# A fused layer on one core: the opening of the first up-projection, and where running sums of squares live

### Which function is being tuned?

```python
def rms_norm(x, g):
    y = x * lax.rsqrt(jnp.mean(x * x, axis=-1, keepdims=True) + EPS)
    return y * g

h = x + 0.5 * swiglu(rms_norm(x, ffn1_norm), ffn1_w_gate, ffn1_w_up, ffn1_w_down)
u = rms_norm(h, mix_norm)
...
```

### Which lines change?

- The eight chunks of x are loaded from ScalarE's DMA queue. SyncE's queue loads the vectors, slab 0, then, after chunk 1 of x has landed, slab 1 and the constants, and after chunk 5 slabs 2 and 3.
- The first two tiles are computed by one routine: per chunk w_hi u_hi and w_hi u_lo of tile 0, with w_hi u_hi of tile 1 beside chunks 4 to 7; then w_lo u_hi of tile 0, w_hi u_lo and w_lo u_hi of tile 1. GpSimd starts its first subtraction once four chunks of u_lo are there.
- The first norm's factor is found per token: four one-column matmuls, a root of 128 x 4, and a matmul that spreads it over the partitions, placed in the fourth tile; the sums stand after the third tile and no longer after the second.
- In all the norms that share one helper the running sum lies in PSUM (aux bank 3); only the last addition writes ssum in SBUF. Copies of p move from aux banks 2 and 3 to 1 and 2.

```diff
-        SPREAD = [1, 3, 4]
+        TAIL_APART = 0
+        SPREAD = [0, 1, 3, 4]
...
-            load(0, A["w_up1"][0])
             sp.dma_start(cols[:, :], A["vectors"]).then_inc(vec_loaded, 16)
-            for c in range(KD):
-                sp.dma_start(h[:, c, :], A["xT"][c]).then_inc(x_loaded[c], 16)
-                if c == 3:
-                    load(1, A["w_up1"][1])
+            load(0, A["w_up1"][0])
+            sp.wait_ge(x_loaded[1], 16)
+            load(1, A["w_up1"][1])
+            sp.dma_start(consts[:, :], A["consts"]).then_inc(consts_loaded, 16)
+            sp.wait_ge(x_loaded[5], 16)
             for n in range(2, RING):
                 load(n, A["w_up1"][n])
-            sp.dma_start(consts[:, :], A["consts"]).then_inc(consts_loaded, 16)
...
+            pool.wait_ge(u_ready, 4)
             lo_run(0, at("down1"))
...
+            for c in range(KD):
+                act.dma_start(h[:, c, :], A["xT"][c]).then_inc(x_loaded[c], 16)
             split_slabs(1)
...
                 act.activation(u_hi[:, c, :], h[:, c, :], ACT.Copy, scale=col("ffn1_norm", c)).then_inc(u_hi_ready, 1)
-            split_slabs(2)
+                if c == 1:
+                    split_slabs(2)
             for c in range(KD):
                 norm_chunk(0, c, None)
-                if c in (3, 7):
+                if c in (1, 4):
                     split_slabs(3 + c // 4)
             act.wait_ge(consts_set, 3)
-            root(0)
+            root_tok(1)
...
-            def add_squares(total, e, first):
+            def add_squares(e, first, last):
                 if first:
-                    dve.tensor_copy(total[:, :], sq[:, e % 2, :]).then_inc(sq_added, 1)
+                    dve.tensor_copy(aux[:, 3, :], sq[:, e % 2, :]).then_inc(sq_added, 1)
                 else:
                     dve.wait_ge(sq_added, e)
-                    dve.tensor_tensor(total[:, :], total[:, :], sq[:, e % 2, :], ALU.add).then_inc(sq_added, 1)
+                    dve.tensor_tensor(ssum[:, :] if last else aux[:, 3, :], aux[:, 3, :], sq[:, e % 2, :], ALU.add).then_inc(sq_added, 1)
...
-            rstd_of_norm(1, 1)
+            dve.wait_ge(consts_loaded, 16)
+            rstd_by_token(1, 1, 0)
             ffn_up(0, "up1")
...
+            def first_tiles():
+
+                def high(t, c):
+                    pe.matmul(acc[:, t, :], w_hi[:, t, blk(c)], u_hi[:, c, :], start=c == 0, stop=False)
+
+                def low_x(t, c):
+                    pe.matmul(acc[:, t, :], w_hi[:, t, blk(c)], u_lo[:, c, :], start=False, stop=False)
+
+                def low_w(t, c):
+                    return pe.matmul(acc[:, t, :], w_lo[:, t, blk(c)], u_hi[:, c, :], start=False, stop=c == KD - 1)
+
+                pe.wait_ge(hi_ready, 1)
+                for c in range(KD):
+                    pe.wait_ge(u_hi_ready, c + 1)
+                    high(0, c)
+                    pe.wait_ge(u_ready, c + 1)
+                    low_x(0, c)
+                    if c == 4:
+                        pe.wait_ge(hi_ready, 2)
+                    if c >= 4:
+                        high(1, 2 * (c - 4))
+                        high(1, 2 * (c - 4) + 1)
+                slabs_ready(0)
+                for c in range(KD):
+                    last = low_w(0, c)
+                last.then_inc(tile_done, 1)
+                for c in range(KD):
+                    low_x(1, c)
+                slabs_ready(1)
+                for c in range(KD):
+                    last = low_w(1, c)
+                last.then_inc(tile_done, 1)
+
             def ffn_up(k, name):
 
                 n0, t0 = plan.first[name]
-                for j in range(RING):
-                    fm_tile(t0 + j, [(n0 + j, b) for b in range(KD)], u_hi, u_lo, (lambda c: (u_ready, KD * k + c + 1)) if j == 0 else None)
-                    if j == (1 if k == 0 else 0):
+                if k == 0:
+                    first_tiles()
+                for j in range(2 if k == 0 else 0, RING):
+                    fm_tile(t0 + j, [(n0 + j, b) for b in range(KD)], u_hi, u_lo, (lambda c: (u_ready, KD * k + c + 1)) if j == 0 else None,
+                            (lambda: spread(0)) if k == 0 and j == 3 else None)
+                    if j == (2 if k == 0 else 0):
                         sums(k)
```

More of the change, by code:

```diff
@@ L467, in load_down @@
                                      w[i * 4 + j // DOWN_SLABS][:, at:at + width]).then_inc(raw_loaded[(n0 + j) % RING], 16)
+            sp.dma_start(cols[:, :], A["vectors"]).then_inc(vec_loaded, 16)
             load(0, A["w_up1"][0])
-            sp.dma_start(cols[:, :], A["vectors"]).then_inc(vec_loaded, 16)
-            for c in range(KD):
-                sp.dma_start(h[:, c, :], A["xT"][c]).then_inc(x_loaded[c], 16)
-                if c == 3:
-                    load(1, A["w_up1"][1])
+            sp.wait_ge(x_loaded[1], 16)
+            load(1, A["w_up1"][1])
+            sp.dma_start(consts[:, :], A["consts"]).then_inc(consts_loaded, 16)
+            sp.wait_ge(x_loaded[5], 16)
             for n in range(2, RING):
                 load(n, A["w_up1"][n])
-            sp.dma_start(consts[:, :], A["consts"]).then_inc(consts_loaded, 16)
             load_up("up1", A["w_up1"], RING)
@@ L728, in ffn_down @@
                             act.activation(p_hi[:, c, :], p_raw[:, c, :], ACT.Copy).then_inc(p_split, 1)
-                            act.activation(aux[:, 2 + c, :], p_raw[:, c, :], ACT.Copy).then_inc(plain_copied, 1)
+                            act.activation(aux[:, 1 + c, :], p_raw[:, c, :], ACT.Copy).then_inc(plain_copied, 1)
                     if m == KD - 1:
@@ L939, in norm_chunk @@
                 dve.wait_ge(sq_ready, e + 1)
-                add_squares(ssum, e, c == 0)
+                add_squares(e, c == 0, e + 1 == SQ[k + 1] - TAIL_APART * (k == 6))
             def u_lo_chunk(k, c, gain):
@@ L1251, in _ @@
                 dve.wait_ge(plain_copied, c + 1)
-                dve.tensor_tensor(p_lo[:, c, :], aux[:, 2 + c, :], p_hi[:, c, :].bitcast(F32), ALU.subtract).then_inc(hid_ready, 1)
+                dve.tensor_tensor(p_lo[:, c, :], aux[:, 1 + c, :], p_hi[:, c, :].bitcast(F32), ALU.subtract).then_inc(hid_ready, 1)
             rstd_by_token(8, 4, 3)
@@ L1322, in _ @@
             link(dve.memset(keep[:, 0:S:CHUNK], 0.0))
-            dve.wait_ge(rstd_spread, 3)
+            dve.wait_ge(rstd_spread, SPREAD.index(4) + 1)
             link(dve.tensor_copy(rstd[:, :], aux[:, 1, :]))
```

### What does the profiler show before the change?

How to read it: one execution, slowest core, us unless ns; L and a number is a source line. 1 busy time by engine, 2 the same in 40 slices (tenths; PEclk the granted TensorE clock), 3 DMA queues, 4 the chain that set the end, 5 groups by cost and what they waited for, 6 DMA issues and landing times.

```text
span 1946.7 us, 23227 instructions
## 1 busy us (share of the span) xinstructions
PE 1875.2 (96%) x8500; PEld 1502.0 (77%) x8500; DVE 864.0 (44%) x1267; ACT 705.0 (36%) x939; POOL 843.8 (43%) x391
## 2 busy tenths in 40 slices
PE   7999999998889899999999999999999999999996
PEld 6888888786777556878888888876887888888885
DVE  6222245215777744434322222246665465555323
ACT  6434322322222343234434422234424344444221
POOL 4444444484556511444444444443333344444441
PEclk9999999998999899999999999999999999999998
DMA  4332333242221211222332333232221222333331
GB/s 167 108 100 94 95 106 90 95 144 72 82 82 59 83 37 48 92 96 87 97 102 92 98 90 98 92 99 77 77 76 55 89 96 97 97 97 94 97 89 43
DMA packets 52528, 174.53 MB, mean 90 GB/s; under 512 B 6368, under 2 KB 6752, under 8 KB 52464
## 3 DMA queue, kind: packets, MB, share of 16 engines
q1 hardware_dynamic: 52288, 173.37, 28.0%
q10 hardware_dynamic: 176, 0.30, 0.1%
HBM read 166.56 MB, written 2.10 MB: 87 GB/s over the span
## 4 chain that ended last, share of the span: by engine, by line
PE 88%; DVE 6%; ACT 2%; issue 1%; POOL 1%; DMA 1%; SPq 0%; DVEq 0%; ACTq 0%; POOLq 0%
PE acc L1451 26%; PE acc L1453 26%; PE acc L1452 26%; PE acc L1505 1%; PE acc L1507 1%; PE acc L1506 1%; PE acc L1646 1%; PE aux L1622 1%; PE aux L1603 1%; ACT w_hi L621 1%; DVE y_sq L961 1%; PE aux L1584 0%; POOL w_lo L544 0%; PE acc L1732 0%; PE acc L1727 0%
## 5 line engine op out<-in xcount | busy, mean ns | idle before, releaser
L544 POOL TENSOR_TENSOR w_lo<-w_raw,w_hi 128x1024 fp32r<-128x1024 f32 (+1 forms) x317 | 755.2, 2385 | 1056.1 <-ACT w_hi L621 1056.0
L1451 PE MATMUL acc<-u_hi,w_lo 128*128 128x512 f32 x1592 | 632.1, 397 | 12.4 <-DVE u_lo L944 8.6
L1452 PE MATMUL acc<-u_lo,w_hi 128*128 128x512 f32 x1592 | 624.7, 392 | 0.0
L1453 PE MATMUL acc<-u_hi,w_hi 128*128 128x512 f32 x1592 | 624.5, 392 | 0.0
L621 ACT ACTIVATE w_hi<-w_raw 128x1024 fp32r<-128x1024 f32 (+1 forms) x317 | 326.7, 1034 | 591.8 <-PE acc L1453 531.1
L1451 PEld LDWEIGHTS acc<-u_hi,w_lo 128*128 128x128 f32 x1592 | 301.2, 189 | 88.3 <-issue 17.7
L1453 PEld LDWEIGHTS acc<-u_hi,w_hi 128*128 128x128 f32 x1592 | 300.7, 189 | 65.2
L1452 PEld LDWEIGHTS acc<-u_lo,w_hi 128*128 128x128 f32 x1592 | 301.1, 189 | 64.2 <-issue 2.0
L1451 PE MATMUL acc<-hid_hi,w_lo 128*128 128x512 f32 x528 | 208.0, 394 | 0.0
L1453 PE MATMUL acc<-hid_hi,w_hi 128*128 128x512 f32 x528 | 207.0, 392 | 0.0
L1452 PE MATMUL acc<-hid_lo,w_hi 128*128 128x512 f32 x528 | 204.9, 388 | 0.0
(11 more groups left out here) (275 smaller groups left out, 2054.5 us busy)
## 6 DMA issues: line engine op xcount, KB each, us to landing
w_raw<-in_w_up SPq DMA_DIRECT2D x132, 512.0 KB, 3.4
w_raw<-in_w_mix SPq DMA_DIRECT2D x69, 512.0 KB, 3.6
w_raw<-in_w_down SPq DMA_DIRECT2D x48, 512.0 KB, 3.5
w_raw<-in_w_gla SPq DMA_DIRECT2D x32, 512.0 KB, 3.4
w_raw<-in_w_down SPq DMA_DIRECT2D x24, 384.0 KB, 3.1
w_raw<-in_w_ple SPq DMA_DIRECT2D x10, 512.0 KB, 3.5
tmp<-tmp SPq DMA_DIRECT2D x36, 64.0 KB, 2.0
h<-in_xT SPq DMA_DIRECT2D x8, 256.0 KB, 6.2
```

The source lines that it names most:

```text
L544: pool.tensor_tensor(w_lo[:, slot, 0:width], w_raw[:, slot, 0:width], w_hi[:, slot, 0:width].bitcast(F32), ALU.subtract).then_inc(lo_ready, 1)
L1451: pe.matmul(o, w_lo[:, slot, columns], x_hi, start=first, stop=False)
L1452: pe.matmul(o, w_hi[:, slot, columns], x_lo, start=False, stop=False)
L1453: return pe.matmul(o, w_hi[:, slot, columns], x_hi, start=False, stop=last)
```

### What were the times without the change?

| | before |
|---|---|
| median of 3 runs | 1949.44 us (1946.76 to 1953.8) |
| the profiled execution: time, span | 1948.5 us, 1946.7 us |
| TensorE matmuls busy | 1875.2 us (96%) |
| VectorE busy | 864.0 us (44%) |
| ScalarE busy | 705.0 us (36%) |
| GpSimd busy | 843.8 us (43%) |
| chain that ended last, TensorE's share | 88% |

### What was predicted before the run?

The matmuls were taken to bound the kernel nearly everywhere (1875.2 of 1946.7 us busy). Gains of 3.4 us less 2.9 us given back left a net gain of 0.5 us: 1949.0 us forecast, between 1945.0 and 1953.0.

### What happened to the run time?

The kernel needs nearly the same time, 0.34% more.

The changed kernel takes 1957.0 us, median of 7 runs (1952.91 to 1961.91), against 1949.44 us (1946.76 to 1953.8, 7 runs) before. The ratio is 1.0034, 95% interval 1.0019 to 1.005: slower by some 6.6 us by the ratio (7.56 us between the medians), where no change was forecast.

What follows compares the result with a forecast made beforehand.

Steps and rivals of the forecast that it cites:

- one block of 2.34 us by GpSimd: In the opening, GpSimd's subtractions fall among u_lo 5 to 8; one 2.34 us block, 1 us counted on the path.
- ScalarE waits for slab 1 after two chunks: In the opening, after eight transfers and two chunks of x, ScalarE waits for slab 1; named without its own cost.
- the rival: Opening: u_lo 5 to 8 each meet a subtraction, 48 matmuls stay slow, 6 us more, 1955 us; slower 0.06.
- The wait for the first sum of squares: In the first 37 us, TensorE's 2.4 us wait goes because the sums now follow the third tile: 2.4 us gained.
- the matmul that spreads the factor: In the first norm, the added spread matmul costs about 0.9 us, estimated from four tile matmuls at 0.22 us.
- waiting for slab 4: After the third tile, slab 4 comes about 13 us after its start, where the work takes 12: 1 us lost.
- the running sums of the later norms in PSUM: In every later norm, additions only move to PSUM, off the matmuls' path: counted as zero.
- The earlier first matmul: At the kernel's start, the first matmul no longer waits for w_lo, nor x behind weights: 1 us gained.

### Why was the prediction wrong?

**The main cause.** The change lets GpSimd make its first w_lo (the low part of a slab of weights) after the fourth chunk of u_lo (the low part of x), just when VectorE makes the other four. In the changed kernel a u_lo that takes 0.75 us alone took up to 2.87 us, and three of them took turns with three subtractions of 2.57 to 2.81 us; the third tile, the first after the two that the change rewrites, began at 32.72 us instead of 25.66. With GpSimd held until the eighth u_lo, and nothing else altered, no u_lo of the opening took over 0.752 us, the third tile began at 26.09 us, and the time went from a ratio of 1.0034 to 1.0007 (0.9998 to 1.0016) of the kernel before. The second, smaller cause is ScalarE's place for rounding slab 1 of the weights: moved behind all chunks of x, with nothing else altered, it brought the third tile to 27.20 us and the ratio to 1.0023 (1.0014 to 1.0032). With both moved the third tile began at 21.90 us and the kernel took 1948.57 us, 0.999 (0.9981 to 0.9998) of before; counted from there, the first cause alone costs 5.30 us at the third tile and the second alone 4.19.

**The step that failed first.** I counted one block of 2.34 us by GpSimd and 1 us of it on the path. The profile before showed one collision, of one u_lo with one subtraction, because only one slab had been rounded by then. In the changed kernel three slabs were: slab 0 and slab 1 had been rounded, and ScalarE rounded slab 2 at 17.22 us, while u_lo were still being made. Every end of a subtraction let one u_lo through and every end of a u_lo let the next subtraction in, so they met as often as the shorter queue was long: three subtractions held three u_lo, here and in the run with slab 1 alone moved. TensorE's waits for these u_lo were 0.34, 1.05 and 1.56 us, 2.95 us in all, and the slower matmuls that came with them cost more than that (the paragraph on the clock).

**The step that I left without a price.** I wrote that ScalarE waits for slab 1 after two chunks, and put nothing in the sum for it. The transfer of slab 1 began only once chunk 1 of x had landed, and took 5.31 us (6.21 to 11.52 us) among the other chunks; ScalarE stood 3.22 us and TensorE 2.99 us. ScalarE's wait held up all that stood behind it, here the six u_hi (the high part of x): with slab 1 moved behind them, all eight were made between 6.92 and 11.92 us without a break.

**The clock, which I had only in the rival.** In the changed kernel the granted clock fell to 0.50, the 1.2 GHz level, at 24 to 28 us, after a stretch in which TensorE had been busy 5.86 of 8.80 us. The last 24 matmuls of the first two tiles took 32.72 - 25.16 = 7.56 us; with GpSimd held they took 26.09 - 20.65 = 5.44 us at a clock of 1.00. So 2.1 us of the loss are pace and not waiting, in these 24 alone. Over the whole opening, from its first matmul to the third tile, TensorE took 24.86 us with 5.94 of waits for u_hi and u_lo, and 17.89 us with 3.01 when GpSimd was held: of 7.0 us between the two, 2.9 are waiting and 4.0 slower matmuls, the restarts after the waits among them. No run separates the two: a run that takes the waits away keeps the clock as well.

**What held.** The wait for the first sum of squares did go. With the loads, splits and first two tiles put back as they were, and the new norm kept (its factor found per token, its sums after the third tile, running sums in PSUM), the third tile began 3.03 us earlier than before. I had 2.4 us, for the wait alone; the sum's own matmuls had moved behind that tile as well. The place of the sums is not the only thing that ends the wait: with the running sum in PSUM no addition was held by GpSimd, and the last one ended at 21.85 us instead of 25.05, ahead of the third tile at 22.63. No run has one without the other. By the fifth tile 1.91 us were given back, where I had 1.9: 0.9 for the matmul that spreads the factor, and 1 us of waiting for slab 4. That wait did not come: in the changed kernel w_lo of slab 4 was ready at 45.58 us, and TensorE, after a wait of 0.31 us for the first eviction, went on at 45.92. In its place stood the sums' own matmuls, 38.16 to 38.97 us, so that the two totals agree by luck. Net, the new norm gained 1.12 us by the fifth tile and 0.76 by the second norm, and the time does not show it: 0.9998 (0.999 to 1.0007) of before. I priced the running sums of the later norms in PSUM at zero, and this run is in line with that, though it cannot tell them from the rest of the new norm.

The earlier first matmul gave 0.69 us where I had 1 us. x came sooner, but slab 0, now asked for at 1.21 us beside x and no longer at 0.75 ahead of it, landed at 6.02 us instead of 4.35. ScalarE, which issued eight transfers in 3.83 us and then loaded its table for 1.28 us, was free only at 5.89; it rounded slab 0 at 6.04 us instead of 4.38.

**The rival.** The way to slower that I named, u_lo 5 to 8 each meeting a subtraction and the first 48 matmuls at the slow pace, 1955 us, is near to what happened, with three meetings instead of four. That its time is so close to the 1957.0 us measured is in part luck: its 6 us were all pace, while the runs show waits for u_lo, pace, and the wait for slab 1, which it did not have. I gave slower by over 0.3% a chance of 0.06. The profile before had already shown a u_lo blocked by a single subtraction, and the diff places the start of the subtractions among the u_lo; that should have earned it far more.

### What carries over to other kernels?

When two engines block each other, count the instructions that will be queued on both sides at that moment, not the one collision that the old trace happens to show: in the two openings here that had work queued on both sides it repeated until the shorter queue was empty. Release the off-path engine after the last instruction of the critical run, not in its middle; here one constant, 8 instead of 4, was worth 6.6 us at the third tile. And an engine that works in order should not be sent to something that has just been asked for while work that has already landed stands behind it.

### What did the runs show of the hardware?

VectorE and GpSimd block each other or not by where VectorE's operands lie, and the change shows both sides. The additions of squares, and the copy that starts each sum, before (all in SBUF; shortest, median, longest in ns):

```profile
L952 DVE TENSOR_TENSOR ssum<-ssum,tmp x42: 676/685/2497, 17.3 to 1929.3; 128x512 f32<-128x512 f32 x42
L949 DVE COPY ssum<-tmp x6: 414/420/2227, 15.0 to 1823.8; 128x512 f32<-128x512 f32 x6
```

and after, with the running sum in PSUM:

```profile
L956 DVE TENSOR_TENSOR aux<-aux,tmp x36: 684/692/700, 24.4 to 1922.9; 128x512 f32<-128x512 f32 x36
L956 DVE TENSOR_TENSOR ssum<-aux,tmp x6: 680/684/692, 29.6 to 1938.0; 128x512 f32<-128x512 f32 x6
L953 DVE COPY aux<-tmp x6: 679/682/696, 23.6 to 1832.6; 128x512 f32<-128x512 f32 x6
```

The median of the additions is the same within 7 ns and their tail of 2.5 us is gone, while u_lo, whose inputs h and u_hi are both in SBUF, was held up to 2.87 us. The Trainium skill says on its page "SBUF — State Buffer", in "Who interferes with whom", that a VectorE instruction with two SBUF inputs contends with a GpSimd instruction that reads SBUF, and that one with at most one SBUF input does not unless it runs in a mode that uses two ports; these rows of the additions agree. The copy has one SBUF input, and yet it took 2.20 us at 15.02 us in the kernel before, beside a subtraction that ran from 14.54 to 16.94; with the old opening and the sums in PSUM it took 0.70 us at 15.07, inside a subtraction that ran from 14.60 to 17.01. So the number of SBUF inputs alone does not tell; the copy from SBUF to SBUF is the faster one when alone (0.42 us against 0.68) and the one that was held; no row tells which mode it ran in. The sums in PSUM thus spare VectorE its long additions, but with the old opening put back around them the ratio was 0.9998 (0.999 to 1.0007); past the opening TensorE waits no less for them, 2.2 us at the last norm both before and after.

TensorE's opening runs at the slow pace whatever feeds it: in every kernel here its matmuls, where they follow each other without a wait, first start 0.43 us apart and later 0.23 us. The change comes at 13.8 us in the kernel before and at 19.2 us in the changed one, although the granted clock reads 1.00 for the whole time before. The Trainium skill gives, in "TensorE: Matmul & The Clock Gate", "Wait — 56ns, not 53.3ns?", 426.7 ns between starts of 512 columns at 1.2 GHz; the pace agrees with that. The column of the profile does not, because the trace has no record of the clock so early: the first one, at the full level, stands at 13.88 us before and at 19.37 us after, and the column counts what has no record as 1.00. In the first microseconds the pace is to be read, not the column.

A stage far from the opening, in which the kernels differ at most by where VectorE's additions lie, also differed between profiled executions: from the second norm's sums to the third's it took 536.2 to 536.4 us in three of the six kernels and 539.2 to 539.7 in the others. The granted clock in it differs too (the kernel before, then the one with the old opening; columns as in the windows above):

```profile
640.00:700.00 60.00, 49.67 (x183) 29.71 (x182) 38.37 (x92) 24.98 (x54) 23.47 (x14) 0.86 0.20 66
```

```profile
640.00:700.00 60.00, 48.30 (x162) 28.38 (x162) 37.06 (x90) 23.18 (x51) 22.15 (x13) 0.77 0.20 66
```

Such a difference is half of the effect that was studied here. What is concluded above therefore rests on where the third tile starts and on the ratios of many runs, not on one span against another.
